# Feed-forward gate and up with exchanged roles: weights held in TensorE, tokens moving

**Profile.** One profiled execution on the slowest core, in us unless ns is written; L12 is line 12 of the kernel. 1 busy time (PEld: TensorE's weight loads), 2 busy tenths in 40 slices (PEclk: granted clock), 3 DMA queues, 4 the chain that ended last, 5 costly groups with the idle time before them and its releaser, 6 DMA issues. The chain is left out here.

```text
span 2529.1 us, 30472 instructions
## 1 busy us (share of the span) xinstructions
PE 2516.6 (100%) x11622; PEld 2077.8 (82%) x11622; DVE 1544.9 (61%) x2115; ACT 1134.6 (45%) x1441; POOL 0.2 (0%) x4
## 2 busy tenths in 40 slices
PE   9999999999999999999999999999999999999999
PEld 7777778888888888888888888888888888888887
DVE  6666664466556555557556765567557757664554
ACT  5444434444444444443545454444435555544443
POOL 0000000000000000000000000000000000000000
PEclk9999999999999999999999999999999999999999
DMA  9655456666666666655656555565665455456554
GB/s 269 209 170 159 135 165 193 190 214 191 190 182 188 184 191 191 189 186 188 194 194 204 186 181 175 166 185 186 190 188 175 156 171 177 155 182 183 186 190 135
DMA packets 234786, 464.20 MB, mean 184 GB/s; under 512 B 19290, under 2 KB 26112, under 8 KB 234272
## 3 DMA queue, kind: packets, MB, share of 16 engines
q1 hardware_dynamic: 233440, 458.37, 58.1%
q10 hardware_dynamic: 1216, 4.07, 0.5%
HBM read 459.90 MB, written 2.49 MB: 183 GB/s over the span
## 5 line engine op out<-in xcount | busy, mean ns | idle before, releaser
L1529 DVE TENSOR_TENSOR w_lo<-raw,w_hi 128x1024 fp32r<-128x1024 f32 x864 | 1040.7, 1219 | 797.7 <-ACT w_hi L1117 778.9
L1117 ACT ACTIVATE w_hi<-raw 128x1024 fp32r<-128x1024 f32 x864 | 905.2, 1056 | 1132.3 <-PE acc L485 1022.9
L483 PE MATMUL acc<-w_hi,x_hi_A 128*128 128x512 f32 x1880 | 744.1, 396 | 1.6 <-DVE w_lo L1529 1.6
L485 PE MATMUL acc<-w_hi,x_lo_A 128*128 128x512 f32 x1880 | 732.8, 390 | 0.0
L484 PE MATMUL acc<-w_lo,x_hi_A 128*128 128x512 f32 x1880 | 732.0, 389 | 0.0
L483 PE MATMUL acc<-w_hi,x_hi_B 128*128 128x512 f32 (+1 forms) x1216 | 473.2, 389 | 0.0
L485 PE MATMUL acc<-w_hi,x_lo_B 128*128 128x512 f32 (+1 forms) x1216 | 470.2, 387 | 0.0
L484 PE MATMUL acc<-w_lo,x_hi_B 128*128 128x512 f32 (+1 forms) x1216 | 469.8, 386 | 0.0
L483 PEld LDWEIGHTS acc<-w_hi,x_hi_A 128*128 128x128 f32 x1880 | 353.1, 188 | 84.1 <-issue 11.3
L485 PEld LDWEIGHTS acc<-w_hi,x_lo_A 128*128 128x128 f32 x1880 | 352.9, 188 | 74.7
L484 PEld LDWEIGHTS acc<-w_lo,x_hi_A 128*128 128x128 f32 x1880 | 353.3, 188 | 71.0 <-issue 0.5
(11 more groups left out here) (268 smaller groups left out, 1279.8 us busy)
## 6 DMA issues: line engine op xcount, KB each, us to landing
raw<-in_w_in_dram SPq DMA_DIRECT2D x376, 512.0 KB, 4.0
raw<-in_w_ffn_gate_dram SPq DMA_DIRECT2D x88, 512.0 KB, 4.1
raw<-in_w_ffn_up_dram SPq DMA_DIRECT2D x88, 512.0 KB, 4.4
raw<-in_w_ffn_down_dram SPq DMA_DIRECT2D x88, 512.0 KB, 4.6
raw<-in_w_out_dram SPq DMA_DIRECT2D x32, 512.0 KB, 4.5
raw<-in_w_mem_kv_dram SPq DMA_DIRECT2D x32, 512.0 KB, 4.8
raw<-in_w_mla_out_dram SPq DMA_DIRECT2D x32, 512.0 KB, 4.7
raw<-in_w_o_dram SPq DMA_DIRECT2D x32, 512.0 KB, 4.8
```

The source lines that it names most:

```text
L483: mm(o, xh, hi[:, k, :], start=(kt == first_k), stop=False)
L485: last = mm(o, xl, hi[:, k, :], start=False, stop=(kt == (last_k or c.kts) - 1))
L1117: ins = act.activation(w_hi[:, s, 0:n], raw[:, r, 0:n], ACT.Copy)
L1529: ins = dve.tensor_tensor(w_lo[:, s, 0:n], raw[:, r, 0:n], w_hi32[:, s, 0:n], ALU.subtract)
```

**Starting point.**

| | before |
|---|---|
| median of 3 runs | 2531.77 us (2530.76 to 2532.56) |
| the profiled execution | 2530.93 us |
| its span | 2529.1 us |
| TensorE matmul busy | 2516.6 us (100%), 11622 instructions |
| TensorE weight load busy | 2077.8 us (82%), 11622 instructions |
| VectorE busy | 1544.9 us (61%) |
| ScalarE busy | 1134.6 us (45%) |
| granted clock of TensorE, 700 to 1180 us | 1.00 |

**Computes.**

```python
z = rmsnorm(h, norm_ffn_g)
ff = (silu(z @ w_ffn_gate) * (z @ w_ffn_up)) @ w_ffn_down   # D_FF = 5632
h = h + ff
```

**Patch.** In gate and up, 128 weight columns are the stationary operand and all 256 tokens move: each contraction tile has four groups of three matmuls of 256 columns in place of two groups of three of 512. The output has inner values in its partitions and tokens along its columns, as the down product wants it, so the transposes, the copy to `stage` and the copy out of `banks` go. The token factor now lies along the free axis: half of it is spread over all partitions once (`r_rows`, by a product of ones with a diagonal) and multiplied at gate; up's factor is put off to the sum after the down product. At gate VectorE first scales `acc` into `hid`, ScalarE takes one tanh of `hid`, and VectorE completes the silu; at up one VectorE multiply writes straight into `ffT`.

```diff
+TURNED = ("ffn_gate", "ffn_up")
...
+            def turned_granule(c, g, bank):
+                pe.wait_ge(lo_done, G.at(1))
+                s = G.slot(SPL)
+                hi = w_hi[:, s, :].rearrange("p (k n) -> p k n", k=c.per)
+                lo = w_lo[:, s, :].rearrange("p (k n) -> p k n", k=c.per)
+                for k in range(c.per):
+                    kt = g * c.per + k
+                    xh, xl = XH[c.x][:, kt, :], XL[c.x][:, kt, :]
+                    for n in range(CW // P):
+                        o = acc[bank][:, n // 2, (n % 2) * S:(n % 2 + 1) * S]
+                        cols_n = slice(n * P, (n + 1) * P)
+                        mm(o, hi[:, k, cols_n], xh, start=(kt == 0 and n % 2 == 0), stop=False, skip_group_check=True)
+                        mm(o, hi[:, k, cols_n], xl, start=False, stop=False, skip_group_check=True)
+                        last = mm(o, lo[:, k, cols_n], xh, start=False, stop=(kt == c.kts - 1), skip_group_check=True)
+                last.then_inc(w_used, 1)
+                G.n += 1
...
             with_turn(chunks[0], cols(xres, 3), (0, 2, 4, 6))
+            def factors(bk, s):
+                for t in range(T):
+                    last = mm(bk[:, t * P:(t + 1) * P], ones, r_diag[:, t, :], start=True, stop=True)
+                return last
+            unit(factors)
             chunk(chunks[1])
             def ffn_pair(mem=None):
                 chunk(chunks[0])
-                for _ in range(2):
-                    unit(turn_pair)
...
-            def ffn_pass(units=2, mem=None):          # ScalarE
-                gated()
-                skip_units(units)
+            def ffn_pass(mem=None):
+                W.split_next()
+                act.wait_ge(act_req, W.R.at(1))
+                act.activation(etmp[:], hid[:], ACT.Tanh).then_inc(act_done, 1)
...
             def ffn_pass(i, ...):                     # VectorE
                 W.split_next()
-                take_silu(hid, gate_c)
+                dve.wait_ge(w_used, W.E.next(gate_c.grans))
+                TT(hid4, a[:].rearrange("p t (k s) -> p (t k) s", s=S), four_by, ALU.mult).then_inc(acc_free[...], 1)
+                ask_high()
...
+                STT(hid, etmp[:], 1.0, hid, ALU.add, ALU.mult).then_inc(step, 1)
-                if not first:
-                    take_hidden(i - 1)
                 W.split_next()
                 dve.wait_ge(w_used, W.E.next(up_c.grans))
-                for t in range(T):
-                    ins = STT(hid[:, t, :], a[:, t, :], r_square[:, t:t + 1], hid[:, t, :], ALU.mult, ALU.mult)
+                TT(into, a[:].rearrange("p t (k s) -> p (t k) s", s=S), hid4, ALU.mult).then_inc(acc_free[...], 1)
...
-                for p in range(2):
-                    CP(stage[...], hid[:, :, p * 256:(p + 1) * 256]).then_inc(unit_src, 1)
...
-                ins = TT(x, bankt[:, 2 * t:2 * t + 2, :], x, ALU.add)                # after down
+                ins = STT(x, bankt[:, 2 * t:2 * t + 2, :], r_one_ffn[:, t:t + 1], x, ALU.mult, ALU.add)
...
-                TT(cols(xres, k), a[:], cols(xres, k), ALU.add)
+                for t in range(T):
+                    v = xres[:, t, k * CW:(k + 1) * CW]
+                    ins = STT(v, a[:, t, :], r_one_ffn[:, t:t + 1], v, ALU.mult, ALU.add)
```

More of the change, by code:

```diff
@@ L323, in build @@
         ffT = area(0, 44).rearrange("p (k s) -> p k s", s=S)
+        hid = work[:, 0:1024].rearrange("p (t n) -> p t n", t=T)
+        r_rows, ones, r_diag = work[:, 1024:1024 + S], work[:, 1280:1280 + P], work[:, 1408:1408 + S].rearrange("p (t n) -> p t n", t=T)
         fin_g = area(8, 8)
@@ L362, in build @@
         r_final, r_two_half = sm[:, 108:110], sm[:, 112:114]
-        r_half, r_square = sm[:, 114:116], sm[:, 116:118]
+        r_half, r_one_ffn = sm[:, 114:116], sm[:, 116:118]
         r_mem, r_mem_half = sm[:, 118:120], sm[:, 120:122]
@@ L468, in _ @@
             mm = pe.matmul
+            def turned_granule(c, g, bank):
[14 more added lines that the diff above has]
+                G.n += 1
             def granule(c, g, bank, first_k=0, last_k=None):
+                if c.name in TURNED:
+                    turned_granule(c, g, bank)
+                    return
                 pe.wait_ge(lo_done, G.at(1))
@@ L760, in _ @@
                 ffn_pair(k)
-            with engine_loop(pe, (n - 5) // 2, {G: 32, C: 4, U: 4}):
+            with engine_loop(pe, (n - 5) // 2, {G: 32, C: 4}):
                 ffn_pair()
@@ L775, in _ @@
                 activations()
-            with_pairs(next_one("mem_k"), 2)
+            one("mem_k")
             with_pairs(next_one("mem_k"), 4)
@@ L1315, in _ @@
             product_and_turn("B", GCOL["norm_ffn_g"])
-            def ffn_pass(units=2, mem=None):
-                gated()
-                skip_units(units)
+            def ffn_pass(mem=None):
+                W.split_next()
+                act.wait_ge(act_req, W.R.at(1))
+                act.activation(etmp[:], hid[:], ACT.Tanh).then_inc(act_done, 1)
+                W.R.n += 1
+                done_chunk()
+                W.more()
                 plain()
@@ L1324, in _ @@
             n = FF // CW
-            ffn_pass(0)
+            skip_units(1)
+            ffn_pass()
             W.some(1)
@@ L1331, in _ @@
                 ffn_pass(mem=k)
-            with engine_loop(act, (n - 7) // 2, {W.G: 32, W.E: 32, W.C: 4, W.R: 2, W.U: 4}):
+            with engine_loop(act, (n - 7) // 2, {W.G: 32, W.E: 32, W.C: 4, W.R: 2}):
                 ffn_pass()
@@ L1337, in _ @@
             ffn_pass()
-            skip_units(2)
             plain()
@@ L2053, in _, with ffn_pass @@
             dve.wait_ge(step, V.next())
-            TT(r_square, sm[:, 2:4], r_half, ALU.mult).then_inc(step, 1)
-            dve.wait_ge(step, V.next())
-            hid = work[:, 0:1024].rearrange("p (t n) -> p t n", t=T)
-            gate_c, up_c = next(cc for nm, _, cc in SEG if nm == "ffn_up")
-            def take_hidden(i):
-                for p in range(2):
[L2063 to L2067, removed]
+            CP(r_one_ffn, sm[:, 2:4])
+            dve.memset(ones, 1.0)
+            for t in range(T):
+                ins = TS(r_diag[:, t, :], ident, r_half[:, t:t + 1], None, ALU.mult)
+            ins.then_inc(unit_src, 1)
+            dve.wait_ge(unit_src, SRC.next())
+            four_by = r_rows.unsqueeze(1).to_broadcast([P, 4, S])
+            hid4 = hid.rearrange("p t (k s) -> p (t k) s", s=S)
+            gate_c, up_c = next(cc for nm, _, cc in SEG if nm == "ffn_up")
+            def ffn_pass(i, mem=None):
                 if mem is not None:
@@ L2072, in ffn_pass @@
                 W.split_next()
-                take_silu(hid, gate_c)
+                dve.wait_ge(w_used, W.E.next(gate_c.grans))
+                a = acc[W.C.slot(2)]
+                W.C.next()
+                if i is None:
+                    dve.wait_ge(unit_done, W.U.at(1))
+                    CP(r_rows, W.bank()[:, 0:S]).then_inc(unit_free, 1)
+                    dve.wait_ge(unit_free, W.U.next())
+                TT(hid4, a[:].rearrange("p t (k s) -> p (t k) s", s=S), four_by, ALU.mult).then_inc(acc_free[W.C.slot(2, -1)], 1)
+                dve.wait_ge(acc_free[W.C.slot(2, -1)], W.C.rounds(2, 1))
+                ask_high()
                 if mem is not None:
@@ L2076, in ffn_pass @@
                         ask_high()
-                if not first:
-                    take_hidden(i - 1)
+                W.more()
+                dve.wait_ge(act_done, W.R.next())
+                STT(hid, etmp[:], 1.0, hid, ALU.add, ALU.mult).then_inc(step, 1)
+                dve.wait_ge(step, V.next())
                 W.split_next()
@@ L2082, in ffn_pass @@
                 W.C.next()
-                for t in range(T):
-                    ins = STT(hid[:, t, :], a[:, t, :], r_square[:, t:t + 1], hid[:, t, :], ALU.mult, ALU.mult)
-                ins.then_inc(acc_free[W.C.slot(2, -1)], 1)
+                into = ffT[:, 0:4, :] if i is None else ffT[:, bass.ds(i * 4, 4), :]
+                TT(into, a[:].rearrange("p t (k s) -> p (t k) s", s=S), hid4, ALU.mult).then_inc(acc_free[W.C.slot(2, -1)], 1)
                 dve.wait_ge(acc_free[W.C.slot(2, -1)], W.C.rounds(2, 1))
@@ L2090, in ffn_pass @@
                     activations()
[L2091 to L2094, removed]
                     row_part(memx, mem)
             n = FF // CW
-            ffn_pass(0, True)
+            ffn_pass(None)
             TWO_PI = 6.283185307179586
@@ L2132, in _ @@
                 ffn_pass(k + 1, mem=k)
-            with engine_loop(dve, (n - 7) // 2, {W.G: 32, W.E: 32, W.C: 4, W.U: 4, W.R: 2, SRC: 4, REQ: 2}) as i:
+            with engine_loop(dve, (n - 7) // 2, {W.G: 32, W.E: 32, W.C: 4, W.R: 2, REQ: 2, V: 2}) as i:
                 ffn_pass(i * 2 + 5)
@@ L2145, in _ @@
             W.more()
-            take_hidden(n - 1)
             def head_norms(x, n, dim, w):
@@ L2242, in add_part @@
```

(5 more changed lines are left out.)

**Predicted.** The prediction took TensorE to bound the kernel. It summed +5 us for the matmuls, -9.7 us for what goes with the transposes and +1 us for the broadcast to some 4 us off: 2528 us, between 2519 and 2543.

**Effect.** Change in run time: +0.72%.

The changed kernel takes 2549.55 us (median of 4 runs, 2549.31 to 2550.44) against 2531.62 us (the kernel before, now the median of 4 runs): slower, ratio 1.0072, 95% interval 1.0059 to 1.0084, or 17.9 us.

What follows compares the result with a forecast made beforehand.

Steps and rivals of the forecast that it cites:

- TensorE bounds the feed-forward stretch: Feed-forward stretch: TensorE's matmuls follow without a wait; VectorE and ScalarE have slack of more than a microsecond per granule.
- the transposes that go: Gate and up: eight transposes removed in each of the 11 passes, 11 x 0.79 = 8.7 us saved.
- the slow matmul after them: Gate and up: the slower first matmul behind the removed transposes, up to a microsecond saved.
- the spreading of the token factors: One small added broadcast, with a short wait for VectorE behind the norm's end: by estimate 1 us, once.
- the new matmul: Gate and up: 4224 matmuls of 256 columns, each with its own 128 x 128 load, taken at 114.5 ns, 5 us more.
- a load of 128 columns hides under 113 ns, if narrowly: Gate and up: a full weight load stays hidden, since eight transposes with full loads take 0.79 us, 99 ns each.
- two small products: Stacked products holding weights and moving 256 tokens: 116.8 ns (loads of 128 and 64 columns), 113.3 ns (32 and 16).
- The strongest way to a slower kernel: Gate and up: every matmul stays at 116.8 ns, costing 15 us, then 2538 us; slower by over 0.2% had chance 0.28.

**Why the prediction was wrong.**

**What was right.** TensorE bounds the feed-forward stretch, and neither VectorE nor ScalarE mattered: nothing in gate and up waits after the change, and the two engines got 12.4 and 3.5 us less busy without any gain. The prediction sized the transposes that go at 8.7 us, plus up to 1 us for the slow matmul after them, and the spreading of the token factors at 1 us. A kernel with the roles exchanged but 512 columns moving (it leaves out half of the weight tiles, so only its time counts), with as many matmuls as before, took 2521.9 us against 2531.5 us: 9.6 us faster. That is the worth of everything in the change except the number of matmuls, and the forecast for it was 8.7 us.

**The main cause.** In these products a matmul with a stationary tile of 128 columns takes 13.3 ns beyond its moving columns, the same for 256, 384 and 512 of them. The change cuts the moving operand from 512 weight columns to 256 tokens, so gate and up pay it 4224 times instead of 2112: 2112 x 13.33 ns = 28.2 us. With the moving operand of the kernel before cut in half and nothing else changed, roles and transposes as they were, it took 2559.0 us, 27.5 us more. 27.5 - 9.6 = 17.9 us is the measured loss. The roles have no part in it: the pace is 120.0 ns per 256 columns with tokens stationary and with weights stationary. What in the tile costs the 13.3 ns, loading its columns or filling as many output partitions, was not told apart.

**The step that failed.** The prediction put the new matmul at 114.5 ns, 5 us in all; it measured 120.0 ns, 28 us. The 114.5 ns lay between the paces of two small products that already held weights and moved 256 tokens, 113.3 and 116.8 ns. The step behind it was that "a load of 128 columns hides under 113 ns, if narrowly", drawn from the transposes, read as 99 ns each. That reading is wrong, and the step would not follow from a right one. The 99 ns are an eighth of the 0.79 us from the first transpose to the next matmul, but that matmul is recorded as starting 0.03 us behind the last transpose. The eight are recorded over 1.03 us, and one takes 0.27 us (groups of the kernel before: mean 273 ns):

```profile
L570 PE MATMUL banks<-cst,stage 128*128 128x128 f32 x282 | 37.4, 273 | 0.0
```

So seven steps take 0.76 us, 109 ns each, and leave 4 ns under 113 and not 14. And the pace of transposes, another kind of matmul that moves 128 columns, bounds at most the time of their own loads; it does not show that a load costs a longer matmul nothing. The 8.7 us for the transposes' removal don't suffer: they were taken from the 0.79 us, which is the time until the stream goes on.

Of the two paces, neither had full tiles throughout: 113.3 ns came with tiles of 32 and 16 columns, and 116.8 ns was an average over tiles of 128 and 64 columns in turn. With 64 columns throughout, the changed kernel ran at 113.4 ns, and (120.0 + 113.4) / 2 = 116.7 ns. So the average fits the mean of two prices and pointed above 116.8 ns for full tiles, though the single steps of that product are even and do not show the two.

It could have been read before. 512 columns at 2.4 GHz are 213.3 ns, and the matmuls followed each other every 226.7 ns. The missing 13.3 ns were there, and the question was whether they belong to a matmul or to its columns. The kernel before has products of 384 columns that answer it (timeline of TensorE):

```profile
1954.01 0.33 PE L485 MATMUL acc<-w_hi,x_lo_B 128*128 128x384 f32 x1
...
1956.09 0.33 PE L485 MATMUL acc<-w_hi,x_lo_B 128*128 128x384 f32 x1
```

12 steps, 2.08 us: 173.3 ns, which is 160.0 + 13.3.

**The other side.** The strongest way to a slower kernel was named rightly (full loads throughout) but priced at the average of 116.8 ns, 15 us and 2538 us; at 120.0 ns it is 28 us.

The Trainium skill, "TensorE: Matmul & The Clock Gate", section "Back-to-back issue gap", gives N / 2.4 + 2.5 ns at full clock as the gap of a single matmul of N columns, without a budget for weight loads; by it 256 columns would take an estimated 109 ns. The trace differs: 120.0 ns, and 226.7 ns for 512, where the rule gives an estimated 216 ns.

**What to carry to other kernels.**

An exchange of roles that keeps the columns streamed can still change the number of matmuls; count them, and charge each the stretch of its pace that its columns don't explain (here 13.3 ns with a 128-column stationary tile), read from two widths in the same trace. Here the moving side was 512 with weights and 256 with tokens, so 28 us for the doubled number of matmuls stood against 9.6 us saved, mostly transposes. Read a pace from start to start within one kind of matmul: a distance that ends at another kind is not a multiple of it. A pace averaged over alternating shapes is no pace of either shape.

**What the runs showed of the hardware.**

- In the products of rounded high and low parts, a matmul of 256, 384 or 512 moving columns with a stationary tile of 128 columns takes its columns at 2.4 GHz plus 13.3 ns, back to back (120.0, 173.3, 226.7 ns).
- With 64 stationary columns 6.7 ns were left of it (113.4 ns for 256 columns), and with 32 and 16 columns in turn as much (113.3 ns): at these widths it does not fall in proportion to the columns loaded.
- It is paid again when the stationary tile stays the same: where the moving operand of the kernel before was cut in half, a token tile served four matmuls in a row, and all ran at 120.0 ns.
- With a stationary tile of 128 columns and a short moving operand the pace stayed near 112 ns, whether 192 columns moved (111.8 ns) or 2 (112.5 ns).
- The record of a load is 192 ns with 128 columns and 134 ns with 64, longer than the pace of its matmuls, 120.0 and 113.4 ns, so loads overlap other work. The Trainium skill, "TensorE: Matmul & The Clock Gate", section "LDWEIGHTS (loading the stationary operand)", has a load take its columns / 1.2 ns, by which 64 columns more are an estimated 53 ns. The records differ by 58 ns.
